# Closing the first mixer of a two-block network in pieces

## The diff under test

The two branches are joined in four pieces of 128 tokens by 512 columns, each right after its last gate, and the attention branch takes its factor 0.5 earlier, at its normalisation (the join then scales by 0.25, and the eviction by nothing). TensorE turns one token block at a time: block 0 behind the last gate product, block 1 behind the first output product. Each turned piece holds four column groups of one token block, ScalarE copies it to `yT`, and an output product waits for its own halves. The first products of a pair of experts wait for half of their gathered columns, and for the other half only ahead of the third quarter of the weights.

```diff
-        mix1 += [("yT", t) for t in range(8)] + [("wo", 0, 0), ("wo", 1, 0), ("xt", 0, 0, 0), ("wo", 0, 1)]
+        mix1 += [("yT", 0, 0), ("yT", 0, 1), ("wo", 0, 0), ("yT", 1, 0), ("yT", 1, 1), ("wo", 1, 0), ("xt", 0, 0, 0), ("wo", 0, 1)]
...
-            te.wait_ge(s["ymd"], 1)
-            for t in range(8):
-                o = opened(("yT", t))
-                for i in range(2):
-                    last = tr(o[:, 128 * i:128 * i + 128], ym[:, i, t::8])
-                last.then_inc(is_full(("yT", t)), 1)
-            te.wait_ge(*read_at(("yT", 7)))
+            def y_columns(i):
+                te.wait_ge(s["ymd"], i + 3)
+                for h in range(2):
+                    o = opened(("yT", i, h))
+                    for k in range(4):
+                        last = tr(o[:, 128 * k:128 * k + 128], ym[:, i, 4 * h + k::8])
+                    last.then_inc(is_full(("yT", i, h)), 1)
+
+            y_columns(0)
...
                     o = opened(("wo", c, i))
-                    mm(o, [(yT[:, t, 128 * i:128 * i + 128], w[c][:, t, :]) for t in range(8)]).then_inc(is_full(("wo", c, i)), 1)
+                    for t in range(8):
+                        if c == 0 and t % 4 == 0:
+                            te.wait_ge(*read_at(("yT", i, t // 4)))
+                        last = te.matmul(o, yT[:, t, 128 * i:128 * i + 128], w[c][:, t, :], start=t == 0, stop=t == 7)
+                    last.then_inc(is_full(("wo", c, i)), 1)
+                    if (c, i) == (0, 0):
+                        y_columns(1)
...
+            for i in range(2):
+                for h in range(2):
+                    o = filled(ac, ("yT", i, h))
+                    ac.copy(yT[:, 4 * h:4 * h + 4, 128 * i:128 * i + 128], four(o)).then_inc(is_read(("yT", i, h)), 1)
...
-                    ve.tensor_scalar(ym[:, i, 128 * h:128 * h + 128], o[:, 0:128], stat[:, 96 + v:97 + v], None, MUL) \
+                    ve.tensor_scalar(ym[:, i, 128 * h:128 * h + 128], o[:, 0:128], stat[:, 96 + v:97 + v], 0.5, MUL, MUL) \
...
-            ve.wait_ge(s["mg"], 8)
-            ve.scalar_tensor_tensor(ym, yh, 0.5, ym, MUL, ADD).then_inc(s["ymd"], 1)
-            ve.memset(halves, 0.5).then_inc(dv.up(), 1)
-            ve.wait_ge(s["dve"], dv.n)
-            for t in range(8):
-                o = filled(ve, ("yT", t))
-                ve.tensor_scalar(yT[:, t, :], o[:, 0:256], halves[:, t:t + 1], None, MUL).then_inc(is_read(("yT", t)), 1)
+                        if m:
+                            y = ym[:, i, 512 * c:512 * c + 512]
+                            ve.wait_ge(s["mg"], 4 * m + 2 * c + i + 1)
+                            ve.scalar_tensor_tensor(y, d, 0.25, y, MUL, ADD).then_inc(s["ymd"], 1)
...
-            sp.wait_ge(s["ymd"], 1)
+            sp.wait_ge(s["ymd"], 4)
             load(4, r2)
-            sp.wait_ge(*full_at(("yT", 7)))
+            sp.wait_ge(*full_at(("yT", 1, 1)))
...
-            te.wait_ge(*read_at(("ga", e // 2, 1)))
             for q in range(4):
+                if q % 2 == 0:
+                    te.wait_ge(*read_at(("ga", e // 2, q // 2)))
                 w = weights(n + q, r2)
```

More of the change, by code:

```diff
@@ L272, in build @@
         xT = sb[:, K0 + 2048:K0 + 4096].rearrange("p (f n) -> p f n", f=8)
-        halves = stat[:, 112:120]
         P6 = Arena(sb, P3.at, MODTOP)
```

## The program it belongs to

```python
def merge_branches(p, y_mla, y_hg, w_out):
    g_mla = jax.nn.sigmoid(p[7].astype(jnp.float32))
    g_hg = jax.nn.sigmoid(p[8].astype(jnp.float32))
    y = g_mla * y_mla.astype(jnp.float32) + g_hg * y_hg.astype(jnp.float32)
    return y.astype(p[7].dtype) @ w_out
...
    x = x + mod_lat[2] * mix_lat
    h_lat = rmsnorm(x, norm_ffn_g[l]) * (1 + mod_lat[4]) + mod_lat[3]
    x = x + mod_lat[5] * moe_ffn(h_lat, ...)     # 32 experts, 4 of them for each token
```

## The kernel as it stood

| what | value |
|---|---|
| time, median of 3 | 2191.77 us (2190.97 to 2195.53) |
| the profiled execution's own time, and its span | 2197.27 us, 2195.6 us |
| busy share: TensorE, VectorE, ScalarE, GpSimd | 93%, 33%, 13%, 7% |
| mean granted clock of TensorE | 0.977 |
| mean busy share of the DMA engines in slices 14 to 28 of 40 (the first block's experts) | 9 tenths or more in each |
| DMA share from 639 to 657 us, just ahead of the first expert | 0.38 |
| chain that ended last: PE, DMA, DVE, ACT | 77%, 16%, 3%, 2% |

### Profiler output for the unedited kernel

The page is one execution under the profiler, slowest core; times in us unless marked ns, Lnnn a source line. Parts: engine busy times, 40 slices in busy tenths (PEclk is TensorE's granted clock), DMA queues, the critical chain, the costliest instruction groups (busy, mean ns, idle before and its releaser), DMA issues.

```text
span 2195.6 us, 22447 instructions
## 1 busy us (share of the span) xinstructions
PE 2041.8 (93%) x9478; PEld 1073.4 (49%) x9478; DVE 732.4 (33%) x1236; ACT 293.7 (13%) x644; POOL 156.2 (7%) x207
## 2 busy tenths in 40 slices
PE   3989999999999999999999999998889999989998
PEld 1654458856453333333333333332368899653333
DVE  2167768425131111111101111111169543332123
ACT  1111120122020111111101111110024121120000
POOL 3122411010000000000000000000020100000100
PEclk7999999999989999999999999999999999989999
DMA  7598820131648999999999999999942312739995
GB/s 278 225 408 320 321 77 23 30 116 73 252 160 362 406 427 428 428 427 428 426 428 427 427 428 427 428 428 427 397 128 77 115 39 77 313 138 420 420 422 231
DMA packets 92280, 648.59 MB, mean 295 GB/s; under 512 B 10064, under 2 KB 15416, under 8 KB 47856
## 3 DMA queue, kind: packets, MB, share of 16 engines
q1 hardware_dynamic: 87504, 640.41, 71.0%
q0 software_dynamic: 4672, 6.68, 1.0%
HBM read 645.94 MB, written 1.11 MB: 295 GB/s over the span
## 4 chain that ended last, share of the span: by engine, by line
PE 77%; DMA 16%; DVE 3%; ACT 2%; issue 1%; POOL 0%; SPq 0%; POOLq 0%; DVEq 0%; ACTq 0%
PE ps L218 34%; PE ps L1665 14%; DMA sb<-in_w_down 9%; PE ps L1692 7%; DMA sb<-in_w_gate_up 6%; PE ps L2567 5%; PE ps L1405 5%; PE ps L2591 3%; PE ps L1654 2%; PE ps L223 2%; PE ps L604 2%; DMA sb<-in_w_in 1%; PE ps L621 1%; PE ps L2039 1%; DVE sb L973 1%
## 5 line engine op out<-in xcount | busy, mean ns | idle before, releaser
L218 PE MATMUL ps<-sb 128*128 128x128 f32 (+4 forms) x3782 | 825.4, 380 | 36.7 <-DMA sb<-in_w_in 11.0
L218 PEld LDWEIGHTS ps<-sb 128*128 128x128 f32 (+1 forms) x3782 | 576.6, 193 | 272.5 <-issue 214.6
L1665 PE MATMUL ps<-sb 128*64 128x512 f32 x2048 | 448.3, 594 | 1.2 <-DMA sb<-in_w_gate_up 0.5
L1665 PEld LDWEIGHTS ps<-sb 128*64 128x64 f32 x2048 | 143.5, 137 | 303.8 <-issue 290.7
L1692 PE MATMUL ps<-sb 128*64 128x512 f32 x1024 | 234.1, 612 | 49.6 <-DMA sb<-in_w_down 28.2
L1782 DVE TENSOR_SCALAR sb<-ps 128x512 f32<-128x512 f32 x32 | 33.5, 1048 | 488.1 <-PE ps L1665 488.1
L1692 PEld LDWEIGHTS ps<-sb 128*64 128x64 f32 x1024 | 87.6, 140 | 185.1 <-issue 185.1
L1416 DVE TENSOR_TENSOR sb<-ps,sb 128x512 f32<-128x512 f32 x64 | 44.2, 691 | 382.8 <-PE ps L1692 294.9
L1748 ACT COPY sb<-ps 128x512 f32<-128x512 f32 x32 | 18.7, 585 | 786.0 <-PE ps L223 786.0
L2567 PE MATMUL ps<-sb 128*64 128x512 f32 x512 | 114.4, 600 | 4.3 <-POOL sb L2664 3.7
L1405 PE MATMUL ps<-sb 128*128 128x512 f32 x256 | 115.4, 593 | 1.9 <-DVE sb L1416 1.9
(11 more groups left out here) (338 smaller groups left out, 1143.7 us busy)
## 6 DMA issues: line engine op xcount, KB each, us to landing
sb<-in_w_gate_up SPq DMA_DIRECT2D x128, 2048.0 KB, 23.8
sb<-in_w_down SPq DMA_DIRECT2D x64, 2048.0 KB, 26.3
sb<-in_w_in SPq DMA_DIRECT2D x24, 2048.0 KB, 8.3
sb<-in_w1e SPq DMA_DIRECT2D x32, 1024.0 KB, 15.9
sb<-in_w3e SPq DMA_DIRECT2D x32, 1024.0 KB, 18.0
sb<-in_w2e SPq DMA_DIRECT2D x32, 1024.0 KB, 19.9
sb<-in_w_ada SPq DMA_DIRECT2D x24, 1024.0 KB, 8.4
sb<-in_w_mod SPq DMA_DIRECT2D x16, 1024.0 KB, 13.0
```

Source lines behind the costliest of these rows:

```text
L218: last = te.matmul(o, l, r, start=i == 0, stop=i == len(pairs) - 1)
L1665: last = te.matmul(ps[64 * h:64 * h + 64, 512 * c:512 * c + 512], xg[k][:, t, 64 * m:64 * m + 64], w[:, at:at + 512], start=False, stop=t ...
```

## Expected

The prediction took one chain through TensorE as the bound; 8.5 us less there, with 0.5 us or more perhaps taken back by late weights, was summed to about 8.2 us, giving 2183.6 us, range 2180.5 to 2188.0.

## Timing with the edit

Change in run time: -0.25%.

The kernel after takes 2189.28 us in the median of 20 executions (2186.6 to 2192.33), beside 2195.6 us for the kernel before (20 executions, 2190.6 to 2199.25): a ratio of 0.9975, 95% interval 0.9968 to 0.9982, or 5.5 us less (4.0 to 7.0). The profiled execution of the kernel after has a span of 2185.0 us, that of the kernel before one of 2195.6 us. These two are a favourable pair: the one of the kernel after, 2186.6 us, is the shortest of its 20.

The account below looks back on a forecast made before the run.

Parts of the forecast that it names:

- The chain: After the last gate product: first output product near 601.2 us, second near 609.0 instead of 617.49, 8.5 us less.
- The late load: Second half of the output weights, landing a median 9.6 us after issue, may take back 0.5 us or more.
- The clock: In the output products: with hardly any idle time the clock should stay up; at 0.51 the first product cost 9.60 us.
- The expert's waits by halves: Ahead of the first expert's products, where the trace shows no gap: next to nothing gained.
- The saturated stream of expert weights moves whole: Behind router and first expert: expert loads wait for that chain's reads, so the weight stream should move forward whole.

## Review

### Why the chain came as predicted and the time did not

**The main cause.** Between the last gate product of the first mixer and its second output product TensorE had waited in one chain: tanh, gate multiply, a join of 2.30 us over 2048 columns, and a turn in eight pieces, each emptied by VectorE, 3.41 us. The change takes the join off that chain by doing three of its four pieces under the last gate products, and overlaps the turn with products. The first output product starts 1.24 us behind the last gate product instead of 7.98, and it runs at full clock, because TensorE is no longer idle ahead of it. From the last gate product to the first expert's products, here called the close, the kernel takes 49.56 us instead of 57.29. Of these 7.7 us, 6.7 are the earlier start; 1.0 more comes in the first two output products, where the full clock gives 2.5 us and the turn of the second token block and a late load of weights take 1.5 of it. Nothing is given back later: between these two traces the distance is 10.68 us at the first expert and 10.6 us at the end, 2.95 us of which existed ahead of the close.

**The chain.** The forecast was a first output product 1.3 us behind the last gate product and a second one, after a late load of output weights, 9.6 us behind it. Measured: 1.24 and 9.59. Right, in size too.

**The late load.** It was priced at 0.5 us or more. TensorE waited 0.35 us for it in the first trace, 0.45 and 0.76 in two others; the load landed 9.53 to 9.92 us behind the gate product. Right in kind and about right in size. But the forecast's own terms, 8.5 us less 0.5 or more, make at most 8.0 us, and its sum says 8.2.

**The clock.** The forecast counted 2.73 us for a first product at the lower clock, from one trace. A cause was argued, and the runs bear it out: with TensorE kept busy in the idle stretch by products that nobody reads the first two output products took 14.00 us instead of 16.47 and 16.03, and the kernel 2.6 us less (0.4 to 4.8); with the join put back whole into the kernel after, 3.7 idle us came back and with them a first product of 8.80 us instead of 7.11. But the size was taken too high and as fixed. By the 14.00 us at full clock the fall cost 2.47 us in one trace of the kernel before and 2.03 in the other, where the close was 56.47 us instead of 57.29. First trace against first the close gains 7.7 us, second against second 6.8, where 8.2 was forecast.

**Neither part alone.** With the join alone in pieces the kernel took 3.1 us less (0.7 to 5.3), with the turn alone by token blocks 3.3 us (1.3 to 5.3); their sum, 6.4, lies between the 5.5 us (4.0 to 7.0) and the 8.8 us (5.9 to 11.9) of the two timings of the whole change (20 executions of each kernel, and later 5 beside 15). In the traces the part from the last gate product to the end of the second output product shrank by 3.7 and 1.8 us against the mean of the two traces of the kernel before, and by 7.2 with both. With the turn alone the idle stretch was still there, and the low clock behind it cost the first product 1.7 us (8.80 for 7.11).

**The expert's waits by halves.** Forecast: next to nothing. The first expert's products follow the bias products without a gap in both traces (655.34 + 1.86 = 657.20; 644.66 + 1.86 = 646.52), and the part from the second output product to the first expert is 32.84 us in both. Right, as far as the traces show; that part was not run alone.

**The saturated stream of expert weights moves whole.** Forecast, and seen: from the first expert's products to the first down products 63.26 and 63.27 us, and the distance of the two kernels is kept to the end.

**What failed is the level from which the sum was taken, and for a smaller part the size of the gain.** 8.2 us were read from a profiled execution of 2197.27 us and taken off 2191.77 us, the median of three executions that spread over 4.6 us. The series of 20 that these three belong to has a median of 2195.6 us, two other series of the same kernel have 2195.85 and 2197.68. The forecast of 2183.6 us lay 5.7 us below the measured 2189.28: 3.8 of them are the level, 1.9 the gain, which is 6.3 us by the medians and 5.5 (4.0 to 7.0) by the ratio. From the right level the sum would have given 2195.6 - 8.2 = 2187.4 us, inside the stated range of 2180.5 to 2188.0. Of the gain, the clock's term was 0.3 to 0.7 us too high, and the second output product, behind its wait, took 7.13 us and not the 6.87 of a product without one. That leaves the 6.8 to 7.7 us of the traces; that the first timing gives less by its scatter and not by a loss is likely, as the later one gives 8.8 us, but not shown.

**What stays open.** In three of the eight traces the clock fell once more in the first pair of experts, which cost 3.3 us up to the first down products and 2.0 to 3.1 us at the end: in the second trace of before, with the filled idle stretch, and with the turn alone. In none of the three traces of the kernel after did it. Whether the change prevents that was not tested; it would add to its gain and would go with the smaller scatter of its times (2186.6 to 2192.33 us, where before had 2190.6 to 2199.25). And seven of the 20 executions of the kernel before took 2190.6 to 2192.03 us, but both of its traces are of 2195.62 us and more. In a series of 23 executions of that kernel with the clock of each measured, the short ones have the higher mean granted clock (2190.59 us at 0.980, 2201.28 us at 0.975). Whether the clock falls in the close of the short ones too was not traced; if it does not, the change gains less there.

### What to carry to other kernels

Where a reduction or a join over all columns stands between two runs of products, do each piece behind its own last producer, and turn and evict one token block while TensorE works on another: the wait and the low clock that follows it go together. Price the clock's part by what it costs in more than one trace, and only where a product that sets the pace lies in the low stretch; under turns that wait for another engine it cost little (with the join alone in pieces 4.22 us from the first turn to the first output product, beside 3.88 at full clock). A gain read from one profiled execution belongs to the time of that execution: before it is taken off a median of three, look how far those three spread.

### What the runs showed of the hardware

- Four products of no use in TensorE's idle stretch made the kernel faster, ratio 0.9988 (0.9978 to 0.9998): the granted clock stayed 1.00 where it had been 0.51 to 0.67.
- About 2.1 idle us of TensorE, with the join alone in pieces, were followed by a granted clock of 0.51, as 3.7 idle us were. How long it stayed low differed between two executions of one kernel: to about 613 us in one, where the turns began at 603.64, to about 608 in the other, where they began at 599.79. The Trainium skill, "TensorE: Matmul & The Clock Gate", section What's actually happening, states that there are two levels and none between. The traces agree where a stretch lies wholly at one of them (0.50 from 604 to 606 us in the kernel before, 1.00 from 613 to 625).
- Keeping the clock up in one place did not keep it up in the next: with the idle stretch filled it was 0.72 from 639 to 657 us and 0.50 from 695 to 700 us, where the first trace of the kernel before had 0.81 and 1.00.
